# A convolution mixer with on-chip 32-token transposes and Toeplitz weights, in place of phase-ordered tokens

## What was changed

In the odd layers the tokens stay in natural order. The work goes in 16 steps: two causal halves of 1024 tokens, 8 groups of 128 channels in each. A step projects and gates two tiles of 512 tokens with full 128x128 weights, transposes the gated values on VectorE in 32x32 blocks (tokens of a block then lie on partitions, for 4 channels at a time), and one step later multiplies them by Toeplitz matrices: for each of 32 groups of 4 channels one 128x128 block-diagonal weight for the same 32-token block and one for the block before. VectorE transposes the result back out of PSUM. The host lays out the Toeplitz taps, 1 MB in f32 for 128 channels. They are loaded twice per layer, and ScalarE, VectorE and DMAs of SyncE's queue copy them onto the diagonal blocks of two zeroed weight buffers (`spread`). The sample tokens ride in the first half's matmuls as 16 more columns. GpSimd adds up all 8 channel groups before a single matmul per tile takes the sums, and the layer norm of the first half overlaps the second half's steps. The ring pages rotate by layer.

```diff
+    glT = [wview(3200 * j, [32, 50], BF16) for j in range(2)]
+    cw = [wview(6400 + 4096 * j, [32, 2, 32], BF16) for j in range(2)]
+    es = [wview(14592 + 1024 * j, [NSEQ, 32], BF16) for j in range(2)]
+    st01 = wview(16640, [NM, NSEQ, 2], BF16)
+    gl_s = wview(17152, [NM, NS], F32)
+    gl = wview(19200, [NM, HIST], F32)
+    wd01 = wview(20160, [NM, 2], BF16)
+    msum, qsum = (wview(20224 + 4096 * j, [2, 512], F32) for j in range(2))
+    sq = wview(28416, [2, 512], BF16)
+    csraw = wview(30464, [NM, NS], F32)
+    glnat = wview(32512, [512], BF16)
+    sg = wview(33536, [512], F32)
+    rstd = wview(35584, [512], F32)
+    dump = wview(35584, [NSEQ, 32], F32)
+    spread = [wview(37632 + 8192 * u, [16, 2, 128], BF16) for u in range(2)]
+    zero_again, zero_once = wview(37632, [832], F32), wview(40960, [3264], F32)
+    last = wview(54016, [NM, 32], BF16)
+    fix = gl_s[:, 0:2, :].rearrange("p a t -> p (a t)").rearrange("p (m s) -> p m s", s=NSEQ)
+    cvb_s, sqb_s = (es[j].rearrange("p s t -> p (s t)").rearrange("p (c t) -> p c t", t=NS) for j in range(2))
...
+    def conv_cols(h):
+        w = 64 if h == 0 else 32
+        return psum[:, 3:3 + w // 16, :].rearrange("p a n -> p (a n)").rearrange("p (c w) -> p c w", w=w)
+    def sums_rhs(h):
+        return [A[:, 4096 * (2 * h + 1) + 1024 * j:4096 * (2 * h + 1) + 1024 * j + 1024] for j in range(2)]
+    MEAN, SQUARE = {0: 5, 1: 7}, 6
+    SPREAD = {0: {"act": (0, 1), "dve": (2,), "sp": (3,)}, 1: {"act": (0,), "dve": (1, 2), "sp": (3,)}}
...
+        with nc.allow_non_contiguous_dma(reason="diagonal blocks of the convolution's weights"):
+            for s in range(16):
+                h, m = s // 8, s % 8
+                SP.wait_ge(*d_cw[s % 2].at((l, s)))
+                SP.wait_ge(*zeroed.at(l))
+                for u in range(2):
+                    if s:
+                        SP.wait_ge(*conv.at((l, s - 1, u)))
+                    for j in SPREAD[h]["sp"]:
+                        SP.e.dma_start(out=spread[u][32 * j:32 * j + 32, :, :, 32 * j:32 * j + 32],
+                                       in_=cw[s % 2][32 * j:32 * j + 32, 16 * u:16 * u + 16]
+                                       ).then_inc(*d_spread[u].up((l, s), 16))
...
+    def load_cw(l, s):
+        POOL.e.dma_start(out=cw[s % 2], in_=cw_d[l // 2, s % 8]).then_inc(*d_cw[s % 2].up((l, s), 16))
...
+    def pool_gather(l, s):
+        h, m = s // 8, s % 8
+        means, squares = (ap.rearrange("p (x n) -> p x n", n=512) for ap in sums_rhs(h))
+        if m:
+            POOL.wait_ge(*tout.at((l, s)))
+            if m > 1:
+                POOL.wait_ge(*gathered.at((l, s - 1, "mean")))
+            if m == 7:
+                POOL.wait_ge(*cacc.at((l, s, 1)))
+            POOL.e.tensor_tensor(out=msum if m < 7 else means, in0=cout_m(l, h, 0) if m == 1 else msum, in1=cout_m(l, h, m), op=ALU.add
+                                 ).then_inc(*gathered.up((l, s, "mean")))
+            POOL.wait_ge(*convsq.at((l, s)))
+            POOL.wait_ge(*gathered.at((l, s - 1)) if m > 1 else convsq.at((l, s - 1)))
+            POOL.e.tensor_tensor(out=qsum if m < 7 else squares, in0=qsum, in1=sq, op=ALU.add
+                                 ).then_inc(*gathered.up((l, s)))
...
         POOL.wait_ge(*hid.at((l - 1, 3, 3, 7)))
+        POOL.e.memset(zero_again, 0.0).then_inc(*zeroed.up(l))
+        for s in range(16):
+            h, m = s // 8, s % 8
+            if h:
+                POOL.wait_ge(*conv.at((l, s - 2, 1)))
+                POOL.wait_ge(*edge.at((l, m)))
+                POOL.e.tensor_copy(glT[s % 2][:, :, 1], last[:, m, :]).then_inc(*edged.up((l, m)))
+            if s:
+                pool_gather(l, s - 1)
+            if s + 2 < 16:
+                for u in range(2):
+                    wait_spread(POOL, l, s, u)
+                load_cw(l, s + 2)
+            if not h:
+                if m + 2 < 8:
+                    POOL.wait_ge(*tin.at((l, s, "s")))
+                    load_es(l, m + 2)
+                POOL.wait_ge(*tin.at((l, s, 1)))
+                POOL.e.tensor_copy(last[:, m, :], glT[s % 2][:, :, 33]).then_inc(*edge.up((l, m)))
...
+        def convolve(s):
+            h, m = s // 8, s % 8
+            cols, g, n = conv_cols(h), glT[s % 2], 48 if h == 0 else 32
+            for bank in range(3, 7 if h == 0 else 5):
+                pe_take(("cv", l, s, bank), tout, (l, s), bank)
+            PE.wait_ge(*tin.at((l, s, 1)))
+            if h:
+                PE.wait_ge(*edged.at((l, m)))
+            per = 8 if h == 0 else 16
+            for u in range(2):
+                wait_spread(PE, l, s, u)
+                for c in range(16 * u, 16 * u + 16):
+                    w = spread[u][:, c - 16 * u]
+                    PE.e.matmul(cols[:, c, 0:n], lhsT=w[:, 0, :], rhs=g[:, c, 2:2 + n], start=(c % per == 0), stop=False,
+                                skip_group_check=True)
+                    lo = 1 if h == 0 else 0
+                    ins = PE.e.matmul(cols[:, c, lo:32], lhsT=w[:, 1, :], rhs=g[:, c, 1 + lo:33], start=False,
+                                      stop=(c % per == per - 1), skip_group_check=True)
+                ins.then_inc(*conv.up((l, s, u)))
+        def sums(h, x):
+            means, squares = sums_rhs(h)
+            bm = pe_take(("lm", l, h, x), centred, (l, h, x, 7), MEAN[x])
+            PE.wait_ge(*gathered.at((l, 8 * h + 7)))
+            PE.e.matmul(psum[:, bm, :], lhsT=mean_b[:], rhs=means[:, 512 * x:512 * x + 512], start=True, stop=True)
+            bq = pe_take(("lq", l, h, x), cstat, (l, h, x), SQUARE)
+            PE.e.matmul(psum[:, bq, :], lhsT=mean_b[:], rhs=squares[:, 512 * x:512 * x + 512], start=True, stop=True
+                        ).then_inc(*lsum.up((l, h, x)))
+        n = 0
+        for s in range(16):
+            h, m = s // 8, s % 8
+            for x in range(2):
+                t = 2 * h + x
+                PE.wait_ge(*normed.at(("c", l, t, 7)))
+                for j, acc, freed, key in ((1, sacc, sigm, (l, s, x)), (0, cacc, glu, (l, s, x, "all"))):
+                    w = pw1_chunk(l, j, m)
+                    b = pe_take(("s" if j else "c", l, s, x), freed, key, n % 3)
+                    n += 1
+                    mm8(psum[:, b, :], lambda k: w[:, k, :], lambda k: at(t)[:, k, :]).then_inc(*acc.up((l, s, x)))
+                if x == 0 and s:
+                    convolve(s - 1)
+            if s == 0:
+                pe_norm(("c", l, 2), 7)
+            if s == 3:
+                pe_norm(("c", l, 3), 7)
+            if s in (9, 10):
+                sums(0, s - 9)
...
-        def project(b, w, blk, k):
-            for q in range(4):
-                ins = PE.e.matmul(parts(psum[32 * q:32 * q + 32, b, :]), lhsT=w[:, k, 32 * blk:32 * blk + 32],
-                                  rhs=phase(q, k), start=(k == 0), stop=(k == 7), skip_group_check=True)
-            return ins
...
-        def convolve(n):
-            r, c = n // 8, n % 8
-            b = pe_take(("cv", l, n), convsq, (l, n), n % 4)
-            PE.wait_ge(*built.at((l, n)))
-            PE.wait_ge(*glu.at((l, 4 * c + 3)))
-            dg = dgs[n % 3]
-            for d in range(SHIFTS[r]):
-                for j in range(4):
-                    ins = PE.e.matmul(psum[32 * j:32 * j + 32, b, d:512], lhsT=dg[:, 9 * j + d, :],
-                                      rhs=gluP[:, 4 * c + j, 0:512 - d], start=(d == 0), stop=(d == SHIFTS[r] - 1),
-                                      skip_group_check=True)
-            ins.then_inc(*conv.up((l, n)))
-        def sums(m):
...
+        def spread_act(s):
+            h = s // 8
+            ACT.wait_ge(*d_cw[s % 2].at((l, s)))
+            ACT.wait_ge(*zeroed.at(l))
+            for u in range(2):
+                if s:
+                    ACT.wait_ge(*conv.at((l, s - 1, u)))
+                for n, j in enumerate(SPREAD[h]["act"]):
+                    ins = ACT.e.activation(out=spread[u][32 * j:32 * j + 32, :, :, 32 * j:32 * j + 32],
+                                           in_=cw[s % 2][32 * j:32 * j + 32, 16 * u:16 * u + 16], func=AF.Copy)
+                ins.then_inc(*aspread.up((l, s, u)))
+        def square(s):
+            h, m = s // 8, s % 8
+            ACT.wait_ge(*tout.at((l, s)))
+            if m > 1:
+                ACT.wait_ge(*gathered.at((l, s - 1)))
+            elif h and m == 0:
+                ACT.wait_ge(*gathered.at((l, 7)))
+            ACT.e.activation(out=sq if m else qsum, in_=cout_m(l, h, m), func=AF.Square, bias=pc(PC_BDW + 8 * i + m)
+                             ).then_inc(*convsq.up((l, s)))
...
-        def build(n):
-            r, c = n // 8, n % 8
-            if n >= 3:
-                DVE.wait_ge(*conv.at((l, n - 3)))
-            DVE.wait_ge(*d_wP[r % 2].at((l, r)))
-            w = wPs[r % 2][:, 4 * c:4 * c + 4, :, :].rearrange("p b d r -> p (b d) r")
-            DVE.e.tensor_tensor(out=dgs[n % 3].rearrange("p d (c r) -> p d c r", r=2),
```

(171 more changed lines are left out.)

682 lines of the change are left out of this document (281 added, 401 removed).

## What the kernel has to compute

```python
D_MODEL = 1024; SEQ = 2048; DEPTH = 4; CONV_WIDTH = 31

def causal_dwconv(g, hist, w_dw, b_dw):
    ext = jnp.concatenate([hist.astype(g.dtype), g], axis=1)
    y = lax.conv_general_dilated(ext, w_dw[:, None, :].astype(g.dtype), window_strides=(1,),
                                 padding='VALID', dimension_numbers=('NWC', 'WIO', 'NWC'),
                                 feature_group_count=D_CONV)
    return y + b_dw.astype(g.dtype), ext[:, -CONV_HIST:]

def conformer_conv_layer(x, hist, g_norm, w_pw1, w_dw, b_dw, ln_g, ln_b, w_pw2):
    h = rmsnorm(x, g_norm)
    z = h @ w_pw1                                                        # (B, L, 2*D_CONV)
    glu = z[..., :D_CONV] * jax.nn.sigmoid(z[..., D_CONV:])
    c, new_hist = causal_dwconv(glu, hist, w_dw, b_dw)
    c = jax.nn.silu(layernorm(c, ln_g, ln_b))
    return x + c @ w_pw2, new_hist

def sqrelu_ffn(x, g_norm, w1, w2):
    h = rmsnorm(x, g_norm)
    return x + jnp.square(jax.nn.relu(h @ w1)) @ w2
```

## Where the time went without the edit

| | |
|---|---|
| time, median of 3 (slowest core) | 2840.88 us (2839.14 to 3273.88) |
| span of the profiled execution | 2852.5 us (cores 2828.3 to 2852.5) |
| TensorE matmul busy | 2695.2 us, 94% |
| VectorE busy | 1702.2 us, 60% |
| ScalarE busy | 843.6 us, 30% |
| GpSimd busy | 329.6 us, 12% |
| chain that ended last | PE 83%, DVE 9%, issue 4% |

### One profiled run, no edit

The page is one execution under the profiler, slowest core; times in us unless marked ns, Lnnn a source line. Parts: engine busy times, 40 slices in busy tenths (PEclk is TensorE's granted clock), DMA queues, the critical chain, the costliest instruction groups (busy, mean ns, idle before and its releaser), DMA issues.

```text
span 2852.5 us, 48750 instructions; the slowest of 8 cores (2828.3 to 2852.5 us)
## 1 busy us (share of the span) xinstructions
PE 2695.2 (94%) x19281; PEld 1267.8 (44%) x19281; DVE 1702.2 (60%) x2328; ACT 843.6 (30%) x1210; POOL 329.6 (12%) x281
## 2 busy tenths in 40 slices
PE   4999999999998899999999999999899798999997
PEld 1444444444543344444444444444455343444443
DVE  4876444357568855545778553334765886445557
ACT  3443112132157322121344222212313763111122
POOL 2320000001055000000033100000102710000000
PEclk8999999999999999999999999999999998899998
DMA  9235304310026204213120812305002250214003
GB/s 198 44 56 77 60 1 59 49 30 7 3 38 92 40 1 60 30 30 47 23 38 9 124 23 38 52 9 79 1 8 34 37 88 0 31 30 60 1 9 114
DMA packets 100990, 123.09 MB, mean 43 GB/s; under 512 B 25920, under 2 KB 66496, under 8 KB 100416
## 3 DMA queue, kind: packets, MB, share of 16 engines
q0 software_dynamic: 69008, 94.32, 22.7%
q1 hardware_dynamic: 31760, 25.66, 3.7%
HBM read 204.26 MB, written 14.15 MB: 77 GB/s over the span
## 4 chain that ended last, share of the span: by engine, by line
PE 83%; DVE 9%; issue 4%; ACT 2%; DMA 1%; POOL 1%; DVEq 0%; ACTq 0%; POOLq 0%
PE psum L662 69%; PE psum L834 8%; PE psum L869 3%; DVE A L1206 3%; PE psum L905 2%; DVE A L1193 1%; DVE X L1222 1%; DMA work<-wsTs 1%; ACT work L979 1%; DVE work L1252 0%; DVE X L1206 0%; DVE ring L1473 0%; PE psum L650 0%; DVE ring L1466 0%; DVE work L1429 0%
## 5 line engine op out<-in xcount | busy, mean ns | idle before, releaser
L662 PE MATMUL psum<-A,ring 128*128 128x512 bf16 (+1 forms) x6656 | 1204.1, 343 | 18.8 <-DVE A L1206 10.6
L662 PE MATMUL psum<-work,ring 128*128 128x512 bf16 (+1 forms) x5120 | 943.1, 346 | 0.0
L662 PEld LDWEIGHTS psum<-A,ring 128*128 128x128 bf16 x6656 | 556.5, 100 | 646.0 <-issue 89.4
L1222 DVE TENSOR_TENSOR X<-psum,X 128x512 f32<-128x512 f32 x660 | 577.8, 882 | 337.5 <-PE psum L662 317.5
L979 ACT ACTIVATE work<-psum 128x512 f32<-128x512 f32 x528 | 314.8, 597 | 1429.3 <-PE psum L662 1389.9
L1252 DVE TENSOR_TENSOR work<-psum,work 128x512 bf16<-128x512 f32 x528 | 361.8, 691 | 554.5 <-ACT work L979 554.2
L662 PEld LDWEIGHTS psum<-work,ring 128*128 128x128 bf16 x5120 | 437.2, 99 | 494.1 <-issue 46.2
L1206 DVE SCALAR_TENSOR_TENSOR A<-X,pcols_sb,n_rt 128x512 bf16<-128x512 f32 x252 | 237.4, 965 | 15.5 <-ACT n_rt L964 15.5
L834 PE MATMUL psum<-A,ring 128*32 128x512 bf16 x4096 | 224.3, 382 | 3.0 <-DVE A L1206 3.0
L944 ACT ACTIVATE A<-X 128x2048 bf16<-128x2048 f32 (+1 forms) x77 | 164.8, 2167 | 70.8 <-DVE X L1222 38.8
L444 POOL DMA_DIRECT2D ring<-ffn_w x48 | 42.6, 892 | 1092.9 <-PE psum L662 1041.4
(11 more groups left out here) (124 smaller groups left out, 1071.4 us busy)
## 6 DMA issues: line engine op xcount, KB each, us to landing
ring<-ffn_w POOLq DMA_DIRECT2D x32, 1024.0 KB, 16.8
ring<-ffn_w POOLq DMA_DIRECT2D x16, 2048.0 KB, 17.6
ring<-c_w_pw POOLq DMA_DIRECT2D x4, 2048.0 KB, 17.4
yT<-X SPq DMA_DIRECT2D x8, 1024.0 KB, 4.3
ring<-ab_w_in POOLq DMA_DIRECT2D x6, 1024.0 KB, 15.1
X<-xT SPq DMA_DIRECT2D x3, 2048.0 KB, 26.4
ring<-ab_w_out POOLq DMA_DIRECT2D x2, 2048.0 KB, 33.9
work<-c_w_pw POOLq DMA_DIRECT2D x2, 2048.0 KB, 17.4
```

Of the source, the lines that this page charges most:

```text
L662: ins = PE.e.matmul(out, lhsT=lhs(k), rhs=rhs(k), start=(k == 0), stop=(k == 7), skip_group_check=True)
L1222: DVE.e.tensor_tensor(out=x, in0=ps, in1=x, op=ALU.add).then_inc(*xnew.up(key))
```

## Measured

The kernel now needs 4.1% more time.

The changed kernel is slower: the ratio of its time to the time before is 1.041, with a 95% interval of 1.0385 to 1.0435, which is 2956 to 2958 us against 2840. The forecast was 2815 us in a range of 2750 to 2890, so the time lies outside it and on the other side. (The chip at times holds some cores of a program at a lower clock; such runs are left out of every ratio here, and they are why the plain median of the changed kernel stands at 3182.84 us.)

What follows compares the result with a forecast made beforehand. TensorE sets the odd mixers' pace before; ideal steps of 9 us would save 95 us, but VectorE's 7 to 12 us, spreading and loads make about 11, some 13 us gained per layer: 2815 us, range 2750 to 2890.

Steps and rivals of the forecast that it cites:

- a small gain: Two odd layers' mixers: each layer gains some 13 us, ending at 2815 us; chance 0.43 of within 2%.
- a step takes about 11 us: Odd layers' mixers, 16 steps per layer: about 11 us each, 176 plus a few at the ends, against 193 before.
- 7 to 12 on VectorE: Each mixer step: two gates of 0.69 us, transposes, block copies, norms or centring, all on VectorE, estimated 7 to 12 us.
- TensorE's own work falls by some 70 us: Odd mixers' convolution: 125 us of matmuls become 65, 60 us saved, and 10 more on the channel sums.
- 32 ns forecast: Convolution's 2,048 matmuls of 31 to 48 columns: 32 ns each, from sixty-four of 64 columns in 2.03 us.
- if the kernel gets slower, DMA is why: small pieces queue behind loads: Odd mixers: steps wait for spread weights, take 14 us, kernel ends near 2900 us; chance 0.25 of slower by over 2%.
- 16.8 us for a load: Odd mixers: the 1 MB weight load of each step lands in 16.8 us, its buffer reused every second step.
- a packet of the pieces' queue at 53 ns: Spreading DMAs of each step: 2,048 pieces of 64 bytes at 53 ns per packet, about 7 us of all engines.

## Looking back

### Why the forecast of a small gain was wrong

**The main cause.** The changed mixer is bound by VectorE, not by TensorE. In the first 240 us of layer 1's mixer VectorE is busy 211 us and TensorE 142, and the convolution's matmuls wait 181.6 us per run for the bf16 transposes. TensorE's idle time over the whole span grew by 178 us (157 to 336), where its busy time fell by 76. Two things make VectorE's list long. First, a write of 2-byte elements 100 bytes apart: the 80 bf16 transposes take 2.5 us each and 0.71 when they write contiguously, 145 us per run. Second, block copies and scaled multiplies run beside GpSimd's additions, and 42 of the 96 copies then take 2.2 to 2.6 us in place of 0.42; without 24 of the 28 pairs of additions VectorE had 94.5 us less to do. With both taken away the ratio to the kernel before went from 1.041 to 0.9971. With only these additions gone it was 1.0198, and with only the write made contiguous, at the price of a strided read by TensorE, 1.0273.

In the trace a copy of 0.42 us that starts just after a GpSimd addition has started takes 2.2 to 2.6 us and ends 0.28 us after the addition; one that starts just before keeps its 0.42. A scaled multiply of two SBUF operands takes 0.74 us alone and up to 2.50 beside an addition (1.3 on average in layer 1's mixer), while one with an operand in PSUM stays at 0.72 to 0.92 and the gate at 0.68 to 0.91. The Trainium skill, page "SBUF — State Buffer", section "Who interferes with whom", says that a VectorE copy in a two-port mode, or an instruction with two SBUF inputs against a GpSimd instruction that reads SBUF, contends for a shared pair of ports that one of them holds for a whole instruction. The trace agrees, in which instructions grow and in that VectorE waits until GpSimd's instruction has ended.

The write with jumps of 100 bytes took 2.5 us against 0.7, and 64 matmuls whose moving operand is read with jumps of 64 bytes took 4.6 us against 1.7 to 2.3. The Trainium skill, page "SBUF — State Buffer", section "Door 1: The DMA port swizzle", says that each access that crosses to a new 16-byte line pays a penalty. The two jumps are both longer than that, and the trace agrees so far; no run here tried a shorter one.

**The forecast that a step takes about 11 us, with 7 to 12 on VectorE.** This is the step of the prediction that failed, in the size of its terms. One of the 16 steps took 16.9 us in the first half, all of it VectorE's. The forecast left the transposes unpriced within a lump of 7 to 12 us: the three in bf16 took 7.6 us where contiguous ones take 2.1, and the two copies and two scaled multiplies took 6.1 us where they take 2.2 without GpSimd beside them (0.75 and 1.42 in the run without most of the additions). Those two excesses are 9.3 us of 16.9; without them the step would have held 7.6 us of VectorE, inside the lump. The forecast saw no row of a strided 2-byte write and no row of VectorE waiting for GpSimd, and took neither as a risk. Even with both gone a step took about 13 us, as TensorE then read with jumps, so the 11 us were not reached in any run.

**The forecast that TensorE's own work falls by some 70 us.** That held: 2695.2 to 2619.6 us of busy time, and 64 matmuls of 31 and 48 columns ran in 1.6 us at full clock (25 ns each) against 32 ns forecast. But it was off the path. The pauses also came with a lower clock, granted at 0.79 in the stage where it had been 0.97: the same 64 matmuls took 2.3 us at the half level.

**The forecast that, if the kernel gets slower, DMA is why: small pieces queue behind loads.** The side was right and the mechanism wrong. With the spreading DMAs left out the cores at the same clock took 2942.9 to 2947.2 us, hardly less than 2944.7 to 2955.3. The loads and pieces were quick (DMA issues in layer 1's mixer: KB each, median us to landing):

```profile
work<-cw POOLq DMA_DIRECT2D x14, 512.0 KB, 5.1
...
work<-work SPq DMA_DIRECT2D x28, 64.0 KB, 2.5
```

The forecast had taken 16.8 us for a load from a row of loads that count 1024 KB each, and these count 512. It had priced a packet of the pieces' queue at 53 ns, and one took 23 in the changed kernel (4.8% of 16 engines' 2955 us over 98,320 packets). Only beside the 2 MB load of the last projection's weights does the chain of layer 1 hold one such DMA of 17 us.

**What wasn't foreseen and helped.** Behind each odd mixer about 20 us come back (82 us late to 62 behind layer 1's; 147 to 127 behind layer 3's, against core 5 of the kernel before). The first 104 us of the MLP behind layer 1's mixer had TensorE busy 89 us at a clock of 0.93 before, and 103 us at 1.00 after. That this comes from the natural order of tokens is argued from the trace, not tested by itself.

**What stays open.** No single kernel had both contiguous writes and reads, no additions and all the rest, so how far below 2833 us this mixer could go isn't known. With writes and reads both contiguous and the additions kept, the cores at a clock of 0.963 or more took 2850 to 2855 us, but that rests on one run with uneven clocks, and its convolution read values at wrong positions. The two causes don't simply add up: singly they gave back 0.021 (additions) and 0.014 (write, less the price of the strided read) of the ratio, together 0.044.

### What to carry to other kernels

Price every VectorE instruction of a new layout by its access pattern, not by its element count: the same 512 elements took 0.7 or 2.5 us. Before moving additions to GpSimd, look at which VectorE instructions will run beside them; if the same event releases both, they can collide in every step. Where a change shortens the busiest engine, add up one step of the second busiest, row by row, and compare it with the step that is hoped for.

### What the runs showed of the hardware

- A 128x512 bf16 output to SBUF took VectorE 0.69 (multiply) and 0.71 us (transpose) when contiguous, and 2.49 and 2.52 with elements 100 bytes apart: with this output the write sets the time, not the operation.
- A 32x1024 bf16 copy of VectorE took 0.42 us alone. Started just after a GpSimd tensor_tensor of 128x1024 f32 (2.3 to 2.6 us), it ended 0.28 us after that one, in all 42 cases of the changed kernel's trace.
- Sixty-four matmuls of 31 and 48 columns took TensorE 1.7 us at the full level of the clock and 2.3 at the half level with contiguous operands. With a moving operand of bf16 that strides 64 bytes they took 4.6 us at either.
